# A transformer block on one core: other buffers and another order of splits where the feed-forward starts, one range reset of semaphores, single waits in the last group

**Profiler page.** One profiled execution on the slowest core, in us unless ns is written; L12 is line 12 of the kernel. 1 busy time (PEld: TensorE's weight loads), 2 busy tenths in 40 slices (PEclk: granted clock), 3 DMA queues, 4 the chain that ended last, 5 costly groups with the idle time before them and its releaser, 6 DMA issues.

```text
span 2511.7 us, 30847 instructions
## 1 busy us (share of the span) xinstructions
PE 2365.1 (94%) x10802; PEld 1940.7 (77%) x10802; DVE 1638.9 (65%) x2105; ACT 1059.2 (42%) x1818; POOL 932.2 (37%) x745
## 2 busy tenths in 40 slices
PE   7888899999979999999699999999999999999998
PEld 6776777777867877778587877887788888888886
DVE  5535788777737777666455546554587787876556
ACT  4324654555526655554311333432343344433343
POOL 2531233323316655554221004111556666555000
PEclk9999999999989999999899999999999999999999
DMA  7756252453264454532656434544223333463353
GB/s 218 208 147 169 80 168 80 123 151 101 76 206 138 132 178 126 156 93 79 213 190 197 134 103 120 145 136 128 86 82 111 110 94 109 157 229 134 101 201 132
DMA packets 369481, 348.16 MB, mean 139 GB/s; under 512 B 25384, under 2 KB 287400, under 8 KB 369328
## 3 DMA queue, kind: packets, MB, share of 16 engines
q1 hardware_dynamic: 364000, 333.09, 43.4%
q10 hardware_dynamic: 5328, 13.11, 1.4%
HBM read 246.59 MB, written 99.53 MB: 138 GB/s over the span
## 4 chain that ended last, share of the span: by engine, by line
PE 48%; DVE 2%; ACT 1%; DMA 1%; issue 0%; POOL 0%; SPq 0%; ACTq 0%; DVEq 0%; POOLq 0%
PE pFfn L71 13%; PE pFfn L73 13%; PE pFfn L72 13%; PE pY L71 2%; PE pY L73 2%; PE pY L72 2%; PE pB L71 1%; PE pB L72 1%; PE pB L73 1%; PE pHT L2777 0%; DMA o_raw<-aT_scratch 0%; DVE wbo_hi L2438 0%; DMA o_raw<-mergedT_scratch 0%; DVE y_sum L2707 0%; DVE y_sum L2709 0%
## 5 line engine op out<-in xcount | busy, mean ns | idle before, releaser
L807 POOL TENSOR_TENSOR p_sum<-p_sum,probs 128x1024 f32<-128x1024 f32 x56 | 136.2, 2432 | 246.3 <-ACT probs L817 246.3
L1313 POOL TENSOR_TENSOR w_sum<-w_sum,w_all 128x512 f32<-128x512 f32 (+3 forms) x128 | 151.8, 1186 | 169.4 <-DVE w_all L1440 160.2
L558 DVE TENSOR_TENSOR win_lo<-win_raw,win_hi 128x1024 fp32r<-128x1024 f32 x96 | 131.0, 1365 | 94.0 <-ACT win_hi L552 93.8
L71 PE MATMUL pFfn<-wd_hi,act_hi 128*128 128x512 f32 x462 | 180.5, 391 | 2.7 <-DVE wd_lo L2625 2.7
L73 PE MATMUL pFfn<-wd_lo,act_hi 128*128 128x512 f32 x462 | 180.2, 390 | 0.0
L72 PE MATMUL pFfn<-wd_hi,act_lo 128*128 128x512 f32 x462 | 180.2, 390 | 0.0
L71 PE MATMUL pZ_a<-hT_hi,win_hi 128*128 128x512 f32 x368 | 150.3, 408 | 20.6 <-DMA hT_lo<-hT_lo_scratch 9.3
L71 PE MATMUL pZ_m<-hT_hi,win_hi 128*128 128x512 f32 x368 | 153.3, 417 | 7.0 <-PEq L2874 6.1
L2622 DVE TENSOR_TENSOR act_lo<-act_raw,act_hi 128x768 fp32r<-128x768 f32 x77 | 85.4, 1109 | 101.0 <-ACT act_hi L2345 100.7
L817 ACT ACTIVATE probs<-pS 128x512 f32<-128x512 f32 x160 | 87.1, 595 | 145.8 <-PE pS L1039 144.9
L72 PE MATMUL pZ_a<-hT_hi,win_lo 128*128 128x512 f32 x368 | 147.4, 401 | 0.0
(11 more groups left out here) (376 smaller groups left out, 7147.1 us busy)
## 6 DMA issues: line engine op xcount, KB each, us to landing
win_raw<-in_w_in SPq DMA_DIRECT2D x96, 512.0 KB, 4.0
ffn_raw<-in_w_up SPq DMA_DIRECT2D x88, 512.0 KB, 5.1
act_raw<-acts_scratch SPq DMA_DIRECT2D x77, 384.0 KB, 3.0
zT_scratch<-z_st SPq DMA_DIRECT2D x96, 256.0 KB, 4.2
sig<-zT_scratch SPq DMA_DIRECT2D x16, 768.0 KB, 6.3
acts_scratch<-act_sums SPq DMA_DIRECT2D x44, 256.0 KB, 2.5
wd_all<-in_w_down SPq DMA_DIRECT2D x44, 256.0 KB, 4.7
hT_hi<-hT_hi_scratch SPq DMA_DIRECT2D x40, 256.0 KB, 4.6
```

Source lines behind the costliest of these rows:

```text
L71: pe.matmul(out, w_hi, x_hi, start=first, stop=False, **kw)
L558: dve.tensor_tensor(self.w_lo[:, g % 2], self.raw[:, g % 2], self.w_hi[:, g % 2].bitcast(F32), ALU.subtract).then_inc(self.split, 1)
L807: pool.tensor_tensor(acc[:, u % 2, :], acc[:, u % 2, :], probs[:, i % 2, :], ALU.add).then_inc(added_up, 1)
L1313: pool.tensor_tensor(w_sum[:, j % 2, d, cols], w_sum[:, j % 2, d, cols], w_all[:, x % RING, cols], ALU.add).then_inc(added_up, 1)
```

**Timings so far.**

- time, median of 3 runs: 2512.56 us (2511.87 to 2515.8)
- the profiled execution: its time, its span: 2513.49 us, 2511.7 us
- busy: TensorE, VectorE, ScalarE, GpSimd: 2365.1, 1638.9, 1059.2, 932.2 us
- mean granted clock of TensorE: 0.973 of full speed
- VectorE's `wg_lo`, `wv_lo` subtractions of the first pass (1536 to 1568 us): 1.21 to 2.28 us each
- the three operations of one convolution in the same stretch: 2.03 us without, 4.67 us with GpSimd at work beside them

**Reference program.**

```python
h = rmsnorm(x, norm_mix_pre)
z = h @ w_in                                     # stage 1: q, k, v and gates; the rest is projected beside stages 2 and 3
a_out = axial_gqa(aq, ak, av, ...) @ w_attn_o    # stage 2: attention
m_out = bidir_mlstm(mq, mk, mv, ...) @ w_mlstm_o # stage 3: mLSTM
merged = sigmoid(ga) * a_out + sigmoid(gm) * m_out
x = x + rmsnorm(merged @ w_out, norm_mix_post)   # stage 4 from here on
h = rmsnorm(x, norm_ffn_pre)
u = h @ w_up                                     # 1024 x 5632: gate and value halves of D_FF = 2816
gate, val = u[..., :D_FF], u[..., D_FF:]
gate = dwconv_centred(gate, conv_w, conv_b)      # width 3 along the tokens
y = (gelu(gate, approximate=True) * val) @ w_down
return x + rmsnorm(y, norm_ffn_post)
```

**Change tried.** Five things are changed. The raw weights and the split value weights of the first pass get buffers of their own, so that the value weights of step 0 and the gate weights of step 1 are loaded and split earlier; TensorE takes both halves of step 0 ahead of the last turn of rows (`turn(NT - 1)`). In the first pass, VectorE splits the gate weights of step `f + 1` ahead of the convolution of step `f`. At the passage to the second pass, P1 and P7 are split first and ahead of the last multiplication, P7's sum of weights waits for less, and GpSimd's `one_pair(NP - 1)` comes after the four sums of weights. `clear` resets a range of semaphores in one instruction. In the last group of the second product, the row at `t == 0` waits for each of its four steps by itself.

```diff
@@ buffers
+            uv_hi, uv_lo = sb("wv_hi_f32", [P, D]), sb("wv_lo_f32", [P, D])
+            sb("gate_raw_f32", [P, D])
...
+            v_hi, v_lo = sb("wv_hi", [P, KD, P], F32R), sb("wv_lo", [P, KD, P], F32R)
+            raw2_gate = sb("ffn_raw2_gate", [P, D])
...
-                raw2 = sb("ffn_raw2", [P, 2, D])
+                sb("over_o_row", [P, 2 * D])
+                raw2_val = sb("ffn_raw2_val", [P, D])
@@ order of splits
         SPLIT = ("P1", "P5", "P7", "P2", "P6", "P4", "P3")
+        SPLIT_FIRST = ("P1", "P7", "P5", "P6", "P2", "P4", "P3")
@@ P7's sum of weights at f == 0
-                return ug_lo[:, CH:2 * CH]
+                return u_st[:, 1, :]
@@ SyncE
             load_up(0)
+            load_up(1, (0,))
...
             sp.wait_ge(h_scaled, NT)
-            load_up(1)
+            load_up(1, (1,))
@@ GpSimd
                     block_sums(f - 1)
-            one_pair(NP - 1)
...
             for name in ("P7", "P5", "P6", "P4"):
                 weights(0, name)
+            one_pair(NP - 1)
@@ ScalarE
                 if t == NT - 3:
                     one_high(0, 0)
+                    one_high(0, 1)
...
             for f in range(NFF):
-                one_high(f, 1)
+                if f:
+                    one_high(f, 1)
                 act.wait_ge(one_gated, f + 1)
...
+                if f + 1 == NFF:
+                    pair_high(0, "P1")
                 act.wait_ge(one_conv, 3 * f + 3)
...
-                    act.wait_ge(pair_made, 4 * f + {"P5": 2, "P7": 3, "P6": 4, "P4": 4}[name])
+                    act.wait_ge(pair_made, 4 * f + {"P5": 2, "P7": 3 if f else 1, "P6": 4, "P4": 4}[name])
...
-            for name in SPLIT[:4]:
+            for name in SPLIT_FIRST[1:4]:
                 pair_high(0, name)
@@ VectorE
                 if t == NT - 2:
                     one_low(0, 0)
+                    one_low(0, 1)
...
             for f in range(NFF):
                 if f:
                     one_multiply(f - 1)
-                one_low(f, 1)
+                    one_low(f, 1)
+                if f + 1 < NFF:
+                    one_low(f + 1, 0)
                 dve.wait_ge(one_kept, f + 1)
                 if f >= 2:
                     dve.wait_ge(one_gelu, f - 1)
                 convolve(f, 0, one_conv, 3 * f)
-                if f + 1 < NFF:
-                    one_low(f + 1, 0)
...
+            pair_low(0, "P1")
+            pair_low(0, "P7")
             one_multiply(NFF - 1)
-            for name in SPLIT[:4]:
-                pair_low(0, name)
+            pair_low(0, "P5")
+            pair_low(0, "P6")
@@ TensorE
             pe.wait_ge(h_lo_done, OWN)
             one_products(0, 0)
+            one_products(0, 1)
             turn(NT - 1)
-            one_products(0, 1)
...
-            pe.wait_ge(act_lo_done, NSTEP)
-            pe.wait_ge(d_lo_done, NSTEP)
             for t in range(6):
                 for n in range(NSTEP - RING, NSTEP):
+                    if t == 0:
+                        pe.wait_ge(act_lo_done, n + 1)
+                        pe.wait_ge(d_lo_done, n + 1)
                     last = down_tile(n, t)
@@ clear
-            for s in semaphores:
-                pool.sem_clear(s)
+            first = min(s.num for s in semaphores)
+            pool.sem_clear(range(first, first + len(semaphores)))
@@ kernel
-    nc = bacc.Bacc("TRN2", target_bir_lowering=False, num_devices=1)
+    nc = bacc.Bacc("TRN2", target_bir_lowering=False, num_devices=1, dynamic_dma_scratch_size=4096)
```

More of the change, by code:

```diff
@@ L1671, in late_half @@
             UE_lo = sb("sums_lo_f32", [P, 3, KH, CH])
-            uv_hi, uv_lo = sb("wv_hi_f32", [P, D]), sb("wv_lo_f32", [P, D])
         with ExitStack() as tokens:
@@ L1697, in late_half @@
                 E_hi, E_lo = sb("sums_hi", [P, 3, KH, CH], F32R), sb("sums_lo", [P, 3, KH, CH], F32R)
-                v_hi, v_lo = sb("wv_hi", [P, KD, P], F32R), sb("wv_lo", [P, KD, P], F32R)
                 acts = sb("act_sums", [P, 4, CH])
@@ L1708, in late_half @@
         y_sum = sb("y_sum", [P, NT, D])
+        sb("below_act_raw", [P, 3 * D])
         a2_raw = sb("act_raw", [P, RING, TH])
@@ L1829, in weight_raw @@
         def weight_raw(w, part):
-            return (ffn_raw if w % 2 == 0 else raw2)[:, part, :]
+            return ffn_raw[:, part, :] if w % 2 == 0 else (raw2_val if part else raw2_gate)[:, :]
         def quarter(w, name):
@@ L1853, in is_split @@
         def is_split(f, name):
-            return NO * f + SPLIT.index(name) + 1
+            return NO * f + (SPLIT if f else SPLIT_FIRST).index(name) + 1
         def source(f, name):
@@ L1973, in _, with load_up @@
             load_m(2)
-            def load_up(w):
+            def load_up(w, parts=(0, 1)):
                 f, tile = w % NFF, w % 2
@@ L1980, in load_up @@
                     sp.wait_ge(one_lo, 2 * (w - 1))
-                for part, col in ((0, f * P), (1, FF + f * P)):
+                for part in parts:
+                    col = part * FF + f * P
                     sp.dma_start(weight_raw(w, part).rearrange("p (t n) -> p t n", n=P), up[:, :, col:col + P])\
@@ L2263, in one_high @@
                     act.wait_ge(one_vald if part else one_gated, w)
-                elif part:
-                    act.wait_ge(o_product, NT)
                 act.activation(flat(v_hi if part else g_hi), weight_raw(w, part), ACT.Copy).then_inc(one_hi, 1)
@@ L2299, in block_high @@
                 act.activation(block_hi(name, kt), block_raw(name, kt), ACT.Copy).then_inc(x_hi_done, 1)
-            for f in range(NFF):
-                one_high(f, 1)
-                act.wait_ge(one_gated, f + 1)
-                act.wait_ge(one_conv, 3 * f)
-                act.activation(gate[:, 1:1 + CH], pF[:, 2 * (f % 2), :], ACT.Copy).then_inc(one_kept, 1)
-                if f + 1 < NFF:
[L2307 to L2314, removed]
             def pair_high(f, name):
@@ L2324, in pair_high @@
                 else:
-                    act.wait_ge(pair_made, 4 * f + {"P5": 2, "P7": 3, "P6": 4, "P4": 4}[name])
+                    act.wait_ge(pair_made, 4 * f + {"P5": 2, "P7": 3 if f else 1, "P6": 4, "P4": 4}[name])
                 act.activation(slot(f, name, False), source(f, name), ACT.Copy).then_inc(pair_hi, 1)
+            for f in range(NFF):
+                if f:
+                    one_high(f, 1)
+                act.wait_ge(one_gated, f + 1)
+                act.wait_ge(one_conv, 3 * f)
+                act.activation(gate[:, 1:1 + CH], pF[:, 2 * (f % 2), :], ACT.Copy).then_inc(one_kept, 1)
+                if f + 1 < NFF:
+                    one_high(f + 1, 0)
+                if f >= 3 and 2 * (f - 3) < NB * KH:
+                    block_high(2 * (f - 3))
+                    block_high(2 * (f - 3) + 1)
+                if f + 1 == NFF:
+                    pair_high(0, "P1")
+                act.wait_ge(one_conv, 3 * f + 3)
+                act.wait_ge(one_act, max(f - 1, 0))
+                act.activation(gelu[:, f % 2, :], conv[:, f % 2, :], ACT.Gelu_apprx_tanh,
+                               bias=conv_b[:, f:f + 1]).then_inc(one_gelu, 1)
             def keep(f, name, out, done):
@@ L2354, in down_high @@
                 act.activation(d_hi[:, n % RING, :], down_raw(DOWN_FROM[DOWN[i]], kp), ACT.Copy).then_inc(d_hi_done, 1)
-            for name in SPLIT[:4]:
+            for name in SPLIT_FIRST[1:4]:
                 pair_high(0, name)
             for f in range(NFF):
-                for name in SPLIT[4:]:
+                for name in (SPLIT if f else SPLIT_FIRST)[4:]:
                     pair_high(f, name)
```

**Effect.** The edit saved 0.81% of the run time.

The changed kernel takes 2494.43 us in the median of 4 runs (2491.96 to 2496.0), against 2514.18 us (2511.87 to 2518.03) for 4 runs of the kernel before. The ratio is 0.9919, with a 95% interval of 0.9902 to 0.9936: 20 us less. The profiled execution took 2495.38 us.

The account below looks back on a forecast made before the run. TensorE, busy 94% of the span, was taken to bound the kernel; savings of 8.5 + 7.5 + 3.3 + 3 = 22 us gave 2490.5 us, range 2484 to 2501 us.

Parts of the forecast that it names:

- the other terms: Everything forecast besides the borders: 8.5 us at the passage, 3.3 in the last group, 3 in the first pass.
- Passage to the second pass: Between first and second pass: P1 and P7 ready during the last value product; 8.5 us of 9.7 saved.
- Last group of the second product: End of the second product: 2.7 us wait and some slow matmuls go, VectorE's row work bounds the tail; 3.3 us.
- Start of the first pass: First pass: waits for `wv_lo` (net 1 us) and `wg_lo` (net 2 us) go; 3 us in the sum.
- The strongest way to the other side: First pass: splits and convolution outlast most of 21 steps, 42 us lost against 19 gained, 2535 us; slower given 0.03.
- the ring: First pass: gate product over gate split, convolution, gelu, value split; about 9.3 us without GpSimd, feared above a step's 11 us.
- 2 us of the 3.3 us: First pass: two `wg_lo` waits and their slow matmuls go, but the next value split may come late; net 2 us.
- Borders: Three borders between stages: one reset instruction saves about 2.6 us at each, with TensorE idle; 7.5 us.

**Why the prediction was right in its sum and wrong in one term.**

The forecast was 2490.5 us (2484 to 2501), 22 us faster; measured were 2494.43 us, a ratio of 0.9919 (0.9902 to 0.9936), 20 us faster. The main cause of the outcome is that TensorE's waits for splits in the feed-forward, and the slow matmuls behind them, went away: in the two traces the first pass is 6.4 us shorter, the passage with the second pass 10.0 us, the second product 3.5 us, 19.9 us in all. That the sum came right is in part luck: the 7.5 us forecast for the borders between the stages gained nothing where they were shortened alone, and the other terms, 14.8 us in the forecast, brought 19.9 in these traces.

- **Passage to the second pass: forecast 8.5 us, measured 10.** The forecast was that a wait of 7.0 us and some 14 matmuls at 0.43 us instead of 0.24, 9.7 us together, would nearly go, since P1 and P7 are split while the last value product runs. With this part of the change alone the kernel took 2502.98 us against 2514.17 us (ratio 0.9960, 0.9945 to 0.9974), its second pass fell from 429.5 to 419.3 us, and no wait was left at the passage. So the mechanism was right and the size short: all of the wait and of the slow matmuls went, not part of them.

- **Last group of the second product: forecast 3.3 us, measured 3.5.** The wait fell from 2.7 to 0.6 us, since three of four steps run before the last split is there, and the clock didn't fall behind it: the second product has 3.4 us at half clock (1.2 instead of 2.4 GHz) before and none after. In the five traces with the old wait the second product took 316.9 to 318.5 us (one of the five had no fall of the clock there), in the three with single waits 314.8 to 314.9 us. No run took this part alone.

- **Start of the first pass: forecast 3 us, measured about 5.** The mechanism was right: the waits for value and gate weights went (3.5 and 3.3 us), and TensorE idled 4.8 us behind the last turn instead, with some six slow matmuls. The size was short. A wait of 1.2 us of the last turn for its own row went too, which the forecast didn't name, and the first pass ran 3.4 us at half clock instead of 10.2. The strongest way to the other side was that the ring from gate product over gate split, convolution, gelu and value split to the next value product would be longer than a step of 11 us in most of the 21 steps, for 2535 us. The chain of the changed kernel shows the ring once, beside GpSimd's sums (start us, us, what):

```profile
1533.29 0.25 PE pFfn L73
1533.67 0.39 issue
1534.06 1.06 ACT wg_hi L2271
1535.18 1.11 issue
1536.28 1.53 DVE conv L2558
1537.84 1.67 DVE conv L2561
1539.53 1.68 DVE conv L2561
1541.34 0.52 issue
1541.86 1.06 ACT wv_hi L2271
1542.94 1.87 DVE wv_lo L2535
1544.86 0.50 PE pFfn L71
```

From the gate product's end at 1533.54 us to the next value product at 1544.86 are 11.3 us, against 11.05 us of matmuls: it was late once, by 0.3 us, and the clock held. The forecast kept 2 us of the 3.3 us and of the slow matmuls behind them, so it had charged a late value split with over 1 us. With the gate split put back behind the convolution, the rest of the change kept, the first pass took 258.8 us and the kernel 2501.27 us, so without the new order of the splits the rest gains nothing here. The unchanged first pass took 256.2 us in the mean of five profiles (254.9 to 257.2), the changed one 251.4 in the mean of two (250.7 and 252.1): a gain of 5 us, where the traces of the kernel before and the changed one alone show 6.4.

- **Borders: forecast 7.5 us, measured 7.7 us at the borders and, taken alone, none in the time.** The step that failed is "with TensorE idle: 7.5 us": I took TensorE's idle time at a border as time that comes off the end. The range reset takes 0.26 us where some 40 single ones, of 44 ns each and with their spacing, took 2.7. With it alone the kernel took 2514.47 and, taken again, 2514.87 us, against 2514.17 and 2514.94 us (ratios 0.9997 and 0.9994, their intervals within 0.9980 to 1.0013); a gain of 7.7 us would be 0.9969. In place of the gain, stages 1 to 3 and the merge of stage 4, which lie around the borders, ran 1351.6 and 1352.0 us instead of 1340.5 us, with 118.3 and 114.8 us at half clock instead of 93.5 us. Half of the 21 to 25 us more is 11 to 12 us, about what the stages grew in these traced executions. Over all runs, 22 with the range reset alone and 34 without, the mean granted clock of each shows that the kernel outside the borders had 13 to 14 us more at half clock, half of which is 6 to 7 us, about the 7.7 us that the borders gave up. So the clock took the gain, and all eight profiles agree: the time of these stages less half of their half-clock time is 1291.0 to 1294.6 us in each.

What stays open is why the clock falls more often there. The falls come behind the same matmuls from trace to trace: one behind the 3838th to 3840th of the 10802 in all eight. Another in stage 3 comes behind the 3515th to 3517th in six of the eight, among them one with single and one with doubled resets; the kernel before and the one with the passage alone don't have it. These are the 20 us around it, 1 us apart in the two kernels, before and after (us, busy us of TensorE, its weight loads, VectorE, ScalarE and GpSimd, granted clock, DMA):

```profile
812.00:832.00 20.00, 19.60 (x98) 16.11 (x98) 15.04 (x22) 7.55 (x13) 11.98 (x10) 1.00 0.43 119
```

```profile
811.00:831.00 20.00, 19.60 (x91) 15.96 (x91) 13.61 (x19) 7.39 (x13) 10.40 (x9) 0.91 0.40 119
```

TensorE is busy for 19.60 us in both, and one lost 7 matmuls to a fall of the clock to 1.2 GHz from 2.4 GHz. The Trainium skill, "TensorE: Matmul & The Clock Gate", section "What's actually happening", says that the gate's watch runs freely and doesn't start anew with the kernel. That the same stretch falls in one execution and not in another agrees with it. But chance alone would average out over runs, and 22 runs with the range reset alone gained nothing over 34 without. Nor is it the border's length as such: with every reset doubled the borders were 9.4 us longer and the kernel 8 us slower (ratio 1.0033, 1.0017 to 1.0050), so a longer border wasn't given back. Whether the reset gains something when it stands with the rest isn't settled either: without it the changed kernel had a ratio of 0.9935 (0.9915 to 0.9955), with it 0.9919. The means over all profiles are 10, 3 and 5 us for the three parts of the feed-forward, 18 of the 20 us, which leaves room for some 2 us from the reset or elsewhere. That the places of buffers, or the smaller scratch for DMA that the diff sets beside the five changes, take part in the longer stages is not excluded: the changed kernel with single resets had 1347.0 us there, 6.5 us over the kernel before, in one profile each.

**What to carry to other kernels.**

A wait of TensorE in a stretch that is otherwise dense can be worth itself plus the slow matmuls behind it: at the passage 7.0 us of waiting gave 10 us. Where weights for the next step need a copy and a subtraction, put these ahead of work that isn't needed before the step after, and follow the ring once with the slowest durations in the trace to see that it stays under the step. Idle time that is shortened in a stage with many short gaps has to be proved by the whole time, over many runs, and the granted clock of the neighbouring stages is the first thing to compare.

**What was not expected of the hardware.**

A reset of a range of some 40 semaphores took 244 to 266 ns, as long as six single ones of 44 ns. Of 1340 to 1352 us in the first stages, 93 to 118 us ran at half clock, and this share alone makes up nearly all of the spread between profiles: 11.5 us of stage time, 3.6 us when half of the half-clock time is taken off. Stage 1, which lies ahead of every reset, took 195.1 us with 19.0 us at half clock in the kernel before and 198.5 us with 25.9 us in the one with the range reset alone, with nothing changed in it.
